# Attention values of two heads in one projection by token, the residual written by ScalarE, and a reordered first layer norm

### Which function is being tuned?

```python
# token mixer: eleven column groups of one projection of x
proj = x @ w_in
y_a = moba_attention(q_a, k_a, v_a)     # 8 heads of 128; with 256 tokens one causal block
y_b = gated_delta_net(q_b, k_b, v_b, z_b, a_b, b_b, conv_w, a_log, dt_bias, norm_w)
merged = sigmoid(gate_a) * (y_a @ w_branch_a) + sigmoid(gate_b) * (y_b @ w_branch_b)
x = layer_norm(DEEPNORM_ALPHA * x + merged @ w_out, ln1_g, ln1_b)
# mixture of experts: 64 experts in 8 groups; 4 groups, then 8 experts are chosen for a token
scores = sigmoid(x @ w_router)
choice = scores + router_bias
group_score = sum(top_k(choice by group, 2))
gidx = top_k(group_score, 4)
eidx = top_k(where(group chosen, choice, -inf), 8)
ffn = routed swiglu experts(x) + shared swiglu(x)
x = layer_norm(DEEPNORM_ALPHA * x + ffn, ln2_g, ln2_b)
```

### Which lines change?

- The value tiles of two heads stand side by side in the order of tiles. `value_pair` makes x the stationary operand and both heads' weights the moving one, 256 columns, so the values come out token by channel; the copy to vT and the transposes of `turn_values` are gone. The order of tiles in attention, of the scores and of ScalarE's and VectorE's work around them changes with it.
- ScalarE writes alpha times x into the four output banks when the merge begins; the eight matmuls of `residual` are gone. The last output projections go head by head over both token halves.
- In the first layer norm the first 128 tokens are scaled by ScalarE and shifted by GpSimd, in halves, instead of one VectorE instruction.
- The four groups are chosen with the maximum and match-replace instructions in place of all comparisons, and a part of the low half of x1 is made later.

```diff
-             [(name, h) for h in range(H) for name in ("qa", "ka", "va", "ga")])
+             [("qa", 0), ("ka", 0), ("ga", 0), ("qa", 1), ("va", 0), ("va", 1), ("ka", 1), ("qa", 2), ("ga", 1),
+              ("ka", 2), ("va", 2), ("va", 3), ("ga", 2), ("qa", 3), ("ka", 3), ("ga", 3)])
+    for _h in range(4, H, 2):
+        TILES += [("qa", _h), ("ka", _h), ("va", _h), ("va", _h + 1), ("ga", _h), ("qa", _h + 1), ("ka", _h + 1),
+                  ("ga", _h + 1)]
     Z_TILES, ATT_TILES, MERGE_TILES = 3 * H, 4 * H, 8 * H
...
         def prob_value(h):
 
             pe.wait_ge(probT_set, h + 1)
-            pe.wait_ge(v_set, h + 1)
+            pe.wait_ge(v_set, h // 2 + 1)
             if h > 0:
                 pe.wait_ge(yalo_set, h)
-            mm(bank[6][:, 0:P], v_nat[:, 0], probT[:, 0], start=True, stop=True)
-            mm(bank[6][:, P:T], v_nat[:, 0], probT[:, 1], start=True, stop=False)
-            mm(bank[6][:, P:T], v_nat[:, 1], probT[:, 2], start=False, stop=True).then_inc(pv_done, 1)
+            value = v_nat[:, :, h % 2]
+            mm(bank[6][:, 0:P], value[:, 0], probT[:, 0], start=True, stop=True)
+            mm(bank[6][:, P:T], value[:, 0], probT[:, 1], start=True, stop=False)
+            mm(bank[6][:, P:T], value[:, 1], probT[:, 2], start=False, stop=True).then_inc(pv_done, 1)
+
+        def value_pair(h):
+
+            n = number["va", h]
+            split_in(n)
+            split_in(n + 1)
+            if h > 0:
+                pe.wait_ge(v_set, h // 2)
+            both = slice(n % 4, n % 4 + 2)
+            for t in range(TT):
+                tokens = slice(t * P, (t + 1) * P)
+                for kc in range(KC):
+                    last = three(bank[2][:, t * T:(t + 1) * T], (xhi[:, kc, tokens], xlo[:, kc, tokens]),
+                                 (whi[:, both, kc], wlo[:, both, kc]), kc == 0, kc == KC - 1)
+            last.then_inc(proj_done, 2)
 
         def attend(h):
 
-            if h > 0:
-                pe.wait_ge(qk_set, h * 2)
-            else:
-                pe.wait_ge(pair_set, 5 * H)
-                pe.wait_ge(kd_set, H)
+            pe.wait_ge(qk_set, h * 2)
             project("qa", h, bank[0])
-            if h > 0:
+            if h % 2 == 1:
                 prob_turn(h - 1)
             project("ka", h, bank[1])
-            if h > 0:
-                pe.wait_ge(vT_set, h)
-            project("va", h, bank[2])
-            if h > 0:
+            if h % 2 == 0:
+                prob_turn(h - 1)
+                value_pair(h)
                 prob_value(h - 1)
-            scores(h)
-            if h > 0:
+                scores(h)
                 pe.wait_ge(ga_set, h)
-            project("ga", h, bank[3])
-            turn_values(h)
+                project("ga", h, bank[3])
+            else:
+                pe.wait_ge(ga_set, h)
+                project("ga", h, bank[3])
+                prob_value(h - 1)
+                scores(h)
 
         def scores(h):
 
...
             mm(bank[4][:, 0:P], qkT[:, 0, 0:P], qkT[:, 1, 0:P], start=True, stop=True)
             mm(bank[4][:, P:3 * P], qkT[:, 0, P:T], qkT[:, 1, :], start=True, stop=True).then_inc(score_done, 1)
 
-        def turn_values(h):
-
-            pe.wait_ge(vT_set, h + 1)
-            if h == 0:
-                pe.wait_ge(z_set, H)
-            for t in range(TT):
-                last = tr(bank[7][:, t * P:(t + 1) * P], vT[:, t * P:(t + 1) * P], ident)
-            last.then_inc(vT_turned, 1)
-
         pe.wait_ge(conv_done, 3 * H)
-        attend(0)
-        pe.wait_ge(qk_set, 2)
+        pe.wait_ge(pair_set, 5 * H)
+        pe.wait_ge(kd_set, H)
+        project("qa", 0, bank[0])
+        project("ka", 0, bank[1])
+        project("ga", 0, bank[3])
+        scores(0)
         project("qa", 1, bank[0])
+        value_pair(0)
+        pe.wait_ge(z_set, H)
         prob_turn(0)
         project("ka", 1, bank[1])
...
-        pe.wait_ge(vT_set, 1)
-        project("va", 1, bank[1])
         scores(1)
+        project("qa", 2, bank[1])
         for n in range(4):
             mean_squares(n)
         prob_value(0)
         pe.wait_ge(ga_set, 1)
         project("ga", 1, bank[3])
+        pe.wait_ge(qk_set, 5)
+        project("ka", 2, bank[1])
         pe.wait_ge(rms_act, 8)
-        turn_values(1)
-        for h in range(2, H):
+        prob_turn(1)
+        value_pair(2)
+        prob_value(1)
+        scores(2)
+        pe.wait_ge(ga_set, 2)
+        project("ga", 2, bank[3])
+        for h in range(3, H):
             attend(h)
...
-        def residual(t):
-
-            for s in range(2):
-                mm(bank[4 + 2 * t + s][:], alpha_eye, x_nat[:, t, s * 512:(s + 1) * 512], start=False, stop=False,
-                   skip_group_check=True)
-
-        pe.wait_ge(vT_set, H)
+        def last_values():
+
+            pe.wait_ge(yalo_set, H)
+            pe.wait_ge(zeros_set, 1)
+            for n in range(4):
+                last = mm(bank[4 + n][:], zeros[:, 0:P], zeros[:], start=True, stop=False, skip_group_check=True)
+            last.then_inc(ready, 1)
+
         for h in range(H):
             if h > 0:
                 pe.wait_ge(gb_set, h)
-            project("gb", h, bank[0], midway=(lambda: prob_turn(H - 1)) if h == 0 else None)
+            project("gb", h, bank[0])
             if h == 0:
-                prob_value(H - 1)
                 pe.wait_ge(szlo_set, 4)
             else:
                 if h < H - 1:
                     split_in(number["wo", h - 1])
                     pe.wait_ge(mlo_set, h)
+                    if h == 1:
+                        pe.wait_ge(x_added, 2 * TT)
                     project_out(h - 1, 0)
                     project_out(h - 1, 1).then_inc(proj_done, 1)
                 pe.wait_ge(mer_vec, MERGE_VEC * h)
-            project("wb", h, bank[1], rhs=(szhi, szlo))
+            project("wb", h, bank[1], rhs=(szhi, szlo), midway=(lambda: prob_turn(H - 1)) if h == 0 else None)
             if h == 0:
-                pe.wait_ge(yalo_set, H)
-                pe.wait_ge(v_set, H)
-                pe.wait_ge(zeros_set, 1)
-                for n in range(4):
-                    last = mm(bank[4 + n][:], zeros[:, 0:P], zeros[:], start=True, stop=False, skip_group_check=True)
-            project("wa", h, bank[2], rhs=(yahi, yalo))
-        pe.wait_ge(alpha_set, 1)
+                prob_value(H - 1)
+                pe.wait_ge(yalo_set, H - 1)
+            project("wa", h, bank[2], rhs=(yahi, yalo), midway=last_values if h == 0 else None, at=KC - 1)
         for h in (H - 2, H - 1):
             split_in(number["wo", h])
+        pe.wait_ge(mlo_set, H - 1)
         for t in range(TT):
-            pe.wait_ge(mlo_set, H - 1)
             project_out(H - 2, t)
-            residual(t)
-            pe.wait_ge(mlo_set, H)
+        pe.wait_ge(mlo_set, H)
+        for t in range(TT):
             project_out(H - 1, t).then_inc(mixed, 1)
...
-                pe.wait_ge(ln_vec, LN_TILE if t == 0 else LN_ALL - 1 + m)
+                if t == 0:
+                    pe.wait_ge(ln_pool, m + 1)
+                else:
+                    pe.wait_ge(ln_vec, LN_ALL - 1 + m)
...
+        def values_out(h):
+
+            act.wait_ge(proj_done, VA_DONE[h // 2])
             if h > 0:
-                value_out(h - 1)
+                act.wait_ge(pv_done, h)
+            A(v_nat[:].rearrange("p t h c -> p t (h c)"), bank[2][:].rearrange("p (t c) -> p t c", t=TT),
+              ACT.Copy).then_inc(v_set, 1)
+
...
         act.wait_ge(conv_done, 3 * H)
         act.wait_ge(cq_set, 4)
         act.wait_ge(pair_set, 5 * H)
-        attend(0)
+        query_key(0, 0)
+        split(ATT_TILES + 4)
+        query_key(0, 1)
+        split(ATT_TILES + 5)
+        gate_out(0)
+        split(ATT_TILES + 6)
         query_key(1, 0)
+        softmax(0)
+        split(ATT_TILES + 7)
+        values_out(0)
+        split(ATT_TILES + 8)
+        split(ATT_TILES + 9)
         prob_out(0)
         query_key(1, 1)
+        split(ATT_TILES + 10)
...
+        value_out(0)
+        softmax(1)
+        gate_out(1)
+        split(ATT_TILES + 12)
+        query_key(2, 1)
+        split(ATT_TILES + 13)
+        prob_out(1)
+        split(ATT_TILES + 14)
+        split(ATT_TILES + 15)
+        values_out(2)
+        value_out(1)
+        softmax(2)
+        split(ATT_TILES + 16)
+        gate_out(2)
+        for n in range(4):
+            act.wait_ge(rms_vec, n + 5)
+            A(pair(szhi, n), pair(szT, n), ACT.Copy).then_inc(szhi_set, 1)
+        for h in range(3, H):
             attend(h)
...
+                    if h == 0:
+                        value_out(H - 1)
                     act.wait_ge(proj_done, n + 1)
                     if h > 0:
                         act.wait_ge(mer_vec, MERGE_VEC * h)
                     A(gtmp[:, 0], bank[0][:, 0:T], ACT.Sigmoid).then_inc(gb_set, 1)
+                    if h == 0:
+                        open_gate(2)
```

(167 more changed lines are left out.)

16 lines of the change are left out of this document (4 added, 12 removed).

### What does the profiler show before the change?

One profiled execution on the slowest core, in us unless ns is written; L12 is line 12 of the kernel. 1 busy time (PEld: TensorE's weight loads), 2 busy tenths in 40 slices (PEclk: granted clock), 3 DMA queues, 4 the chain that ended last, 5 costly groups with the idle time before them and its releaser, 6 DMA issues.

```text
span 878.2 us, 14483 instructions
## 1 busy us (share of the span) xinstructions
PE 857.9 (98%) x5594; PEld 586.9 (67%) x5596; DVE 381.0 (43%) x752; ACT 313.1 (36%) x594; POOL 51.4 (6%) x31
## 2 busy tenths in 40 slices
PE   8999999999999999999999999999999999999995
PEld 7899999999999999765454444545454545454442
DVE  5798996556645555732122122212222222222114
ACT  4855655466455443621122121222222222222122
POOL 1455300000000000100000000000000000000001
PEclk9999999999999999999999999999999999999998
DMA  9956385176579765659999999999999999999971
GB/s 250 253 149 173 98 211 111 45 199 166 154 252 301 208 178 176 243 232 354 357 397 396 383 371 418 421 422 421 422 423 421 422 423 421 422 423 422 420 322 50
DMA packets 134708, 261.94 MB, mean 298 GB/s; under 512 B 14240, under 2 KB 107136, under 8 KB 110080
## 3 DMA queue, kind: packets, MB, share of 16 engines
q1 hardware_dynamic: 134656, 261.21, 80.9%
HBM read 259.74 MB, written 1.44 MB: 297 GB/s over the span
## 4 chain that ended last, share of the span: by engine, by line
PE 87%; DVE 7%; ACT 2%; issue 2%; SPq 1%; DMA 1%; DVEq 0%; ACTq 0%
PE bank L945 25%; PE bank L536 24%; PE bank L988 13%; PE bank L916 8%; PE bank L924 7%; DVE wlo L1439 1%; DMA mixw<-in_w_in 1%; PE bank L866 1%; PE bank L961 1%; PE bank L966 1%; ACT whi L1069 1%; PE bank L908 1%; PE bank L751 1%; PE bank L611 1%; DVE LM L1532 1%
## 5 line engine op out<-in xcount | busy, mean ns | idle before, releaser
L945 PE MATMUL bank<-ring,xg 128*64 128x512 f32 x1024 | 225.2, 592 | 0.0
L945 PEld LDWEIGHTS bank<-ring,xg 128*64 128x64 f32 x1024 | 73.4, 137 | 145.8 <-issue 145.6
L536 PE MATMUL bank<-xhi,whi 128*128 128x256 f32 x576 | 167.4, 291 | 2.2 <-DVE wlo L1439 1.3
L536 PE MATMUL bank<-xlo,whi 128*128 128x256 f32 x576 | 162.8, 283 | 0.0
L536 PE MATMUL bank<-xhi,wlo 128*128 128x256 f32 x576 | 162.8, 283 | 0.0
L1069 ACT ACTIVATE whi<-mixw 128x1024 fp32r<-128x1024 f32 x96 | 101.3, 1056 | 64.9 <-PE bank L536 56.5
L1439 DVE TENSOR_TENSOR wlo<-mixw,whi 128x1024 fp32r<-128x1024 f32 x79 | 102.5, 1303 | 37.3 <-ACT whi L1069 37.1
L988 PE MATMUL bank<-ring,hidT 128*64 128x512 f32 x512 | 116.9, 598 | 0.0
L536 PEld LDWEIGHTS bank<-xhi,whi 128*128 128x128 f32 x576 | 110.2, 191 | 3.3 <-DVE wlo L1439 1.5
L1835 DVE SCALAR_TENSOR_TENSOR yr<-bank,wslot,yr 128x512 fp32r<-128x512 f32 x64 | 48.1, 751 | 144.2 <-ACT yr L1348 144.2
L536 PEld LDWEIGHTS bank<-xlo,whi 128*128 128x128 f32 x576 | 110.4, 192 | 0.2
(11 more groups left out here) (290 smaller groups left out, 876.1 us busy)
## 6 DMA issues: line engine op xcount, KB each, us to landing
ring<-in_w_gate_e SPq DMA_DIRECT2D x64, 1024.0 KB, 8.8
ring<-in_w_up_e SPq DMA_DIRECT2D x64, 1024.0 KB, 10.8
ring<-in_w_down_e SPq DMA_DIRECT2D x64, 1024.0 KB, 10.0
mixw<-in_w_in SPq DMA_DIRECT2D x72, 512.0 KB, 5.1
mixw<-in_w_branch_b SPq DMA_DIRECT2D x8, 512.0 KB, 4.6
mixw<-in_w_branch_a SPq DMA_DIRECT2D x8, 512.0 KB, 4.4
mixw<-in_w_out SPq DMA_DIRECT2D x8, 512.0 KB, 4.3
x_nat<-in_x SPq DMA_DIRECT2D x2, 512.0 KB, 4.8
```

The costliest lines, as they stand in the source:

```text
L536: last = mm(dst, left[l], right[r], start=start and n == 0, stop=stop and n == 2, skip_group_check=True)
L945: last = mm(bank[0][64 * a:64 * a + 64, :], tokens[:, k, 64 * a:64 * a + 64], ring[:, slot + 3 * a:slot + 3 * a + 2, k * FE:(k + 1) * FE], ...
```

### How fast was the old version?

| what | value |
|---|---|
| median time of 3 runs (lowest, highest) | 879.57 us (879.47, 881.11) |
| the profiled execution's own time | 879.99 us |
| its span | 878.2 us |
| TensorE busy | 857.9 us, 98% of the span |
| VectorE busy | 381.0 us, 43% |
| ScalarE busy | 313.1 us, 36% |
| GpSimd busy | 51.4 us, 6% |
| chain that ended last | PE 87%, DVE 7%, ACT 2%, issue 2% |
| expert stretch, 400 to 860 us | TensorE busy 460.00 of 460 us, DMA 0.98, 401 GB/s, granted clock 1.00 |
| GpSimd subtract of 128x1024, mean of 17 | 2415 ns |

### What happened to the run time?

Change in run time: +0.23%.

The changed kernel took 882.10 us (median of 12, 881.19 to 883.10), before took 879.93 us beside it; the ratio is 1.0023, with a 95% interval of 1.0016 to 1.0030. It is slower, by about 2 us, where 874.9 us was forecast, and it lies outside the stated range of 871.0 to 878.6.

The account below looks back on a forecast made before the run. The prediction took TensorE to bound the kernel almost throughout. It summed 1.8 (transposes) + 3.4 (residual) + 1 (solve) - 2 (norm) = 4.2, plus some 0.5 for reordered waits: 4.7 us, so 874.9 us, range 871.0 to 878.6.

Parts of the forecast that it names:

- TensorE bounds the kernel, so a matmul taken from it is worth its time: Almost throughout the kernel: TensorE carries most of the chain; other engines' work counts only where TensorE waits for it.
- Of the residual's 3.4 us, 2 are lost, as VectorE's norm then decides: First layer norm: removing residual matmuls frees 3.44 us, but VectorE holds the second statistics until 358.43, losing 2 us.
- The transposes of the values are worth 1.8 us, and reordered waits 0.5 more: Attention: two value transposes per head cost 0.22 us, 1.8 us for eight heads; reordered waits give some 0.5 more.
- The two-head projection costs as much as the two projections that it replaces: Attention values: 48 matmuls of 256 columns move as many columns as the two replaced, so priced the same.
- About 1 us of waiting in the triangular solve comes back: Triangular solve: a value split moved there removes part of TensorE's waiting for VectorE, 0.43 and 0.67 us in two stretches.
- GpSimd needs 1.2 us for each half of its shift and does not decide: First layer norm: 512-column shifts, each half of 2415 ns, delay first transposes, but the second half's normalised rows come later.
- The group choice saves VectorE 1 us and TensorE 0.3 at most: Choice of groups: saves VectorE about 1 us while TensorE mostly works on the shared expert, so 0.3 us at most.
- The stated way to slower, 882.5 us,: Value pairs and first norm: a 1.2 us split wait at all four pairs, norm through GpSimd 3 us more; slower 0.07.

### Why was the prediction wrong?

The main cause of the measured outcome is a gap that the change opened in TensorE's work beside the first layer norm, and the fall of TensorE's clock behind it. Before, TensorE had matmuls for 4.4 us after the norm's first statistics began; in the changed kernel it had them for 1.3 us. Four of the eight residual matmuls (1.72 us) were gone from there, and six matmuls of the output projection (about 1.4 us) had moved ahead of the statistics with the new order by heads. All of them had run in time that the norm needs on the other engines. Without them TensorE stood still for 3.35 us, and then its granted clock fell from 1.00 to 0.50, from the 2.4 GHz level to that of 1.2 GHz: the first logits took 3.52 us instead of 1.97. With nothing else changed than 14 useless matmuls in that gap, the clock stayed at 1.00 and the kernel took 878.86 us instead of 882.10. With the residual matmuls and the old order of the output projections put back it took 881.61 us, no more than without them. The Trainium skill, in "TensorE: Matmul & The Clock Gate", Part 1, says that "the default state is throttled, and activity releases the throttle"; the trace agrees, with 0.50 after a stretch in which TensorE worked 0.80 of 4 us.

The second cause is VectorE's order of work in attention, worth 2.4 us: with one exchange in it the kernel took 879.70 us instead of 882.10.

Point by point:

- **TensorE bounds the kernel, so a matmul taken from it is worth its time.** This is the step that failed. It holds in a stretch where everything else is ready, as in the experts. Around the first norm it does not: there the chain runs from the statistics (355.20 us) over VectorE, ScalarE and GpSimd to the first transposes (359.81 us, the same as before), and half of the residual's matmuls, with six of the output projection, ran beside it.
- **Of the residual's 3.4 us, 2 are lost, as VectorE's norm then decides.** The second half's statistics came at 358.10, as reckoned (358.43). The sum left out what TensorE would do meanwhile: nothing, for 3.35 us, at a price in clock that comes after the wait. From the norm's statistics to the first expert matmuls the changed kernel took 26.02 us, before 24.54 us; with the gap filled it took 23.23 us (378.41 - 355.18). So 2.79 us of this stretch (26.02 - 23.23) hang on the clock; without its fall the stretch would have been 1.31 us shorter than before, the faster group choice included, close to the 1.4 us that were reckoned to be left.
- **The transposes of the values are worth 1.8 us, and reordered waits 0.5 more.** With the attention part alone in the kernel of before, nothing came of it: 879.98 us against 879.79. The waits went the other way: between 171 and 277 us TensorE waited 1.3 us for other engines before and 2.9 us in the changed kernel, 1.8 of them for low halves of weight tiles. The two-head projection delays the attention values behind it, and VectorE, which works in program order, waited for the high half of those values (7.84 us idle in one case) ahead of a low half that TensorE needed. With only that order exchanged the kernel took 879.70 us, and the way to the first output projection, from a projection near 94 us that the change doesn't touch, was 2.0 us shorter than before (179.6 against 181.7), where 2.8 were reckoned for transposes and solve together. The Trainium skill, in "TensorE: Matmul & The Clock Gate", Part 1, "Architectural detail", calls ScalarE and VectorE "strict FIFO"; the trace agrees, as the low half's input was ready at 213.5 us and its subtraction began at 222.32.
- **The two-head projection costs as much as the two projections that it replaces.** Right: from its first matmul to the one behind it 5.82 us (213.10 to 218.92), and for two projections of before 5.83 (225.20 to 231.03).
- **About 1 us of waiting in the triangular solve comes back.** Right: TensorE's 0.43 and 0.67 us of missing time in two stretches went to zero, and at the second head's scores, with the same weight tiles done, the changed kernel was 1.6 us ahead of before. It was lost again in the rest of attention: by the first output projection the changed kernel was 0.6 us behind before.
- **GpSimd needs 1.2 us for each half of its shift and does not decide.** The price was right, two took 2.50 us; that it does not decide was not quite right. GpSimd's shifts lie on the chain that ended last, and with VectorE doing this work again the stretch from the statistics to the experts took 25.56 us (355.64 to 381.20) for 26.02, and the kernel 881.62 us for 882.10, which their spread hardly separates. The gap, 3.11 us, and the clock of 0.50 stayed.
- **The group choice saves VectorE 1 us and TensorE 0.3 at most.** Right for VectorE: from the sum of the two best to the last group mask it went from 2.4 us (369.87 to 372.27) to 1.3 us (371.82 to 373.15). TensorE's 0.80 us wait for the chosen experts is gone, in the kernel with the filled gap too, which is more than 0.3; what the new choice was worth by itself was not run.
- **The stated way to slower, 882.5 us,** by waits at the value pairs and a norm that costs 3 us more, came out in time (882.10) and in its two places. Its reasons were half right: the norm's cost came from the gap and the clock and not from GpSimd, and most of what was lost at the pairs from VectorE's order. That it met the measured time so closely is in part luck: it put four splits of 1.2 us at the pairs, 4.8 us, where mending the order gave 2.4.

The two causes are separate: with the 14 matmuls and VectorE's exchange together the kernel took 876.04 us, 6.1 us less than the changed kernel, where one alone took off 3.2 and the other 2.4. That is 1.1 us above the forecast. Two things stay open. The new order of the output projections was not run without the removal of the residual. And with both of them undone the wait at the norm was 0.25 us, yet the mean clock was 0.993 or 0.994 in eight executions of 12 (881.0 to 883.3 us) and 0.995 or 0.996 in four (879.2 to 879.8 us). The norm by halves spreads the transposes there (waits of 0.25, 0.57 and 0.64 us). The kernel of before with only the attention part changed, so with the old norm and the old residual, kept to 879.5 to 880.7 us in all its 11 executions; but the kernel before, with both too, had a mean clock of 0.994 in 6 of 50 executions, which took 880.7 to 881.8 us. Where the clock fell in those is not known, so it is not shown that the residual matmuls beside the norm hold it every time.

### What carries over to other kernels?

Before taking matmuls from TensorE, or moving them ahead, ask what chain on the other engines they cover; where that chain ends later than the matmuls, their removal buys a wait, and a wait of some microseconds may be followed by matmuls at half the clock. Look at the granted clock by short stretches around each new gap, and not only at the busy share, which stays high while the clock is low. And when one instruction comes to hold more buffers or stands ahead of other results, go through the order of every engine that works in program order: an old order that was free can put a ready piece of work behind a late one.

### What did the runs show of the hardware that was not expected?

- 14 matmuls whose result nobody reads made the kernel 3.2 us faster, since the granted clock stayed at 1.00 where it had been 0.50 and then 0.75 in two stretches of 4 us.
- The clock can also fall without a long wait: with the residual matmuls and the old order put back, it was 0.67 and then 0.50 in two stretches of 4 us after waits of 0.64 us at most, among transposes and logits of 64 columns. By the mean clock it fell more in eight executions of the same kernel (881.0 to 883.3 us) than in the four others (879.2 to 879.8 us).
- At the lower clock the 16 logit matmuls of 64 columns took 3.52 us against 1.97, and eight transposes 1.90 against 1.04.
